# Norms taken k-tile by k-tile, and a gated unit of three rounded products, in a hybrid decoder step

**Trace summary.** The page is one execution under the profiler, slowest core; times in us unless marked ns, Lnnn a source line. Parts: engine busy times, 40 slices in busy tenths (PEclk is TensorE's granted clock), DMA queues, the critical chain, the costliest instruction groups (busy, mean ns, idle before and its releaser), DMA issues.

```text
span 1814.7 us, 24242 instructions
## 1 busy us (share of the span) xinstructions
PE 1634.4 (90%) x9531; PEld 1203.1 (66%) x9531; DVE 981.0 (54%) x1032; ACT 760.7 (42%) x684; POOL 225.0 (12%) x170
## 2 busy tenths in 40 slices
PE   6799788887999999787966999999999999999994
PEld 4577555664777677655745777777777777777773
DVE  1572274442000000453124888888788888878887
ACT  1342113211111100302114767777767677677773
POOL 0002142003992000100001000000000000000020
PEclk7899888998999999777986999999999999999997
DMA  9437574229634234154436899999999999999993
GB/s 264 144 111 267 186 232 163 70 81 350 242 103 139 88 118 142 49 187 147 148 116 230 290 388 347 356 375 332 365 323 383 318 381 341 371 357 345 379 324 106
DMA packets 241286, 438.08 MB, mean 241 GB/s; under 512 B 18869, under 2 KB 163014, under 8 KB 240968
## 3 DMA queue, kind: packets, MB, share of 16 engines
q1 hardware_dynamic: 224278, 404.71, 63.2%
q10 hardware_dynamic: 14226, 20.22, 3.2%
q0 software_dynamic: 2720, 12.26, 2.0%
HBM read 411.13 MB, written 26.02 MB: 241 GB/s over the span
## 4 chain that ended last, share of the span: by engine, by line
issue 44%; PE 42%; DVE 5%; DMA 5%; ACT 1%; POOL 1%; SPq 0%; POOLq 0%; DVEq 0%; ACTq 0%
PE PS L777 11%; PE PS L802 5%; PE PS L568 4%; PE PS L926 4%; DMA ring<-in_ada_w 3%; PE PS L605 2%; PE PS L761 2%; DVE arena L1402 2%; PE PS L520 2%; PE PS L681 2%; PE PS L551 1%; PE PS L650 1%; PE PS L532 1%; PE PS L845 1%; PE PS L665 1%
## 5 line engine op out<-in xcount | busy, mean ns | idle before, releaser
L1010 PE MATMUL PS<-exact 128*112 128x512 f32 (+1 forms) x3360 | 759.8, 384 | 28.2 <-DVE exact L1402 28.2
L1010 PEld LDWEIGHTS PS<-exact 128*112 128x112 f32 x3360 | 563.6, 176 | 206.6 <-DVE exact L1402 39.2
L1402 DVE TENSOR_TENSOR exact<-arena,exact 128x2048 fp32r<-128x2048 f32 (+1 forms) x160 | 346.6, 2182 | 75.9 <-ACT exact L1328 74.9
L1328 ACT ACTIVATE exact<-arena 128x2048 fp32r<-128x2048 f32 (+1 forms) x160 | 292.4, 1833 | 131.9 <-PE PS L1010 131.9
L1402 DVE TENSOR_TENSOR exact<-ring,exact 128x2048 fp32r<-128x2048 f32 (+3 forms) x128 | 255.7, 2009 | 67.0 <-ACT exact L1328 66.8
L1328 ACT ACTIVATE exact<-ring 128x2048 fp32r<-128x2048 f32 (+2 forms) x128 | 216.6, 1706 | 58.6 <-PE PS L1010 58.5
L777 PE MATMUL PS<-xh,ring 128*128 128x320 f32 x704 | 192.4, 437 | 9.8 <-DVE xh L1426 9.8
L777 PEld LDWEIGHTS PS<-xh,ring 128*128 128x128 f32 x704 | 135.2, 192 | 67.0 <-DVE xh L1426 10.3
L1402 DVE TENSOR_TENSOR arena<-arena 128x512 f32<-128x512 f32 (+10 forms) x155 | 101.1, 689 | 42.2 <-PE PS L734 19.1
L1955 POOL TENSOR_TENSOR exact<-ring,exact 128x256 fp32r<-128x256 f32 x8 | 20.6, 2581 | 726.8 <-ACT exact L1328 726.8
L1402 DVE TENSOR_TENSOR arena<-work,PS 128x320 f32 x22 | 10.7, 488 | 182.3 <-PE PS L777 182.3
(11 more groups left out here) (240 smaller groups left out, 1341.1 us busy)
## 6 DMA issues: line engine op xcount, KB each, us to landing
arena<-in_moe_w_in SPq DMA_DIRECT2D x80, 1024.0 KB, 7.1
ring<-in_ada_w SPq DMA_DIRECT2D x48, 1024.0 KB, 7.0
ring<-in_moe_w_in SPq DMA_DIRECT2D x48, 1024.0 KB, 7.2
arena<-in_moe_w_out SPq DMA_DIRECT2D x48, 1024.0 KB, 7.4
ring<-in_moe_w_out SPq DMA_DIRECT2D x32, 1024.0 KB, 7.6
arena<-in_moe_w_in SPq DMA_DIRECT2D x32, 768.0 KB, 6.1
ring<-in_moe_w_in SPq DMA_DIRECT2D x32, 768.0 KB, 4.7
ring<-in_ffn_w_in SPq DMA_DIRECT2D x22, 1024.0 KB, 7.0
```

The source lines that it names most:

```text
L1010: last = pe.matmul(out, a[x], w[y], start=first and m == 0, stop=end and m == 2)
L1328: A(wparts[0][:, j % HRING, 0:n], eslab(j)[:, 0:n], ACT.Copy).then_inc(sem("rounded"), 1)
L1402: return V.tensor_tensor(out, a, b, op)
```

**Starting point.**

| what | value |
|---|---|
| PE (TensorE products) busy | 1634.4 us, 90% |
| DVE (VectorE) busy | 981.0 us, 54% |
| ACT (ScalarE) busy | 760.7 us, 42% |
| mean granted TensorE clock | 0.934 of full |
| L1328 rounding of a 128x2048 slab (ACT), mean | 1833 ns |
| L1402 subtraction for the rest of a slab (DVE), mean | 2182 ns |
| L1415 reciprocal 128x320 (DVE), ahead of the dense gate | 2.17 us |
| a 1 MB slab of the modulation weights, issue to landing, median | 7.0 us |
| the last HGRN2 output product ends, by the chain that ended last | 418.42 us |
| the last bias of the first modulation (DVE) starts | 42.33 us |

**Computes.**

```python
def _rmsnorm(x, w):
    y = xf * lax.rsqrt(jnp.mean(xf * xf, axis=-1, keepdims=True) + NORM_EPS)
    return (y * w.astype(jnp.float32)).astype(x.dtype)
...
        h = _rmsnorm(x, norm_w[layer, 0]) * (1.0 + sc1) + sh1
        # layer 0: HGRN2 recurrence; layer 1: S5 state space
        x = x + g1 * m
        h = _rmsnorm(x, norm_w[layer, 1]) * (1.0 + sc2) + sh2
        # layer 0: dense SwiGLU (FF 2816); layer 1: top-2-of-8 SwiGLU experts
        x = x + g2 * f
...
    # end of the S5 mixer, the gated unit: w_glu is 1024 x 2048
    z = jax.nn.gelu(y).astype(h.dtype)
    za, zb = jnp.split(z @ w_glu, 2, axis=-1)
    return za * jax.nn.sigmoid(zb), xs_re[-1], xs_im[-1]
```

**Patch.** All four norms inside the trunk are taken tile by tile. ScalarE squares a k-tile as soon as its residual is done, TensorE adds its sum product between the following matmuls, and VectorE scales tile by tile while ScalarE adds the shift of the prompt tokens; a k-tile is announced when its shift is added. The first norm's square, sum and root move among the first modulation products. The gated unit splits z and the slabs into a rounded part (ScalarE) and a rest (VectorE) and adds three fp32r products; its slabs come in the order b, a. The S5 Toeplitz block moves ahead of the last tile of the dense output product. Cut to its core:

```diff
+        with nc.sbuf_tensor("xh", [P, 2 * KT * T], F32) as xh:
+            pass
+        xr = sb("xr", [P, 2 * KT * T], F32R)
...
+        zparts = [exact[:, x0:x0 + KT * T].rearrange("p (k t) -> p k t", k=KT), xr[:, KT * T:].rearrange("p (k t) -> p k t", k=KT)]
...
+        def glu_bank(pair, m, sub):
+            return 4 * (pair % 2) + (sub if m else 2 * (1 - sub))
...
-            with sp.Fori(0, 2) as i:
-                for j in range(4):
-                    put(s_glu + j, gw[:, :, bass.ds(i * 512 + (j % 2) * D + (j // 2) * 256, 256)], more=i * 4)
+            for j in range(8):
+                at = (1 - j % 2) * D + (j // 2) * 256
+                put(s_glu + j, gw[:, :, at:at + 256])
...
+            norms = [1]
             for q in pairs0:
                 mod_rows(q, 0, q % 2)
                 mod_rows(q, 1, q % 2)
+                if q == 0:
+                    pe.wait_ge(sem("squares"), 1)
+                    for k in range(KT):
+                        last = pe.matmul(PS[:, 7, 0:T], const[:, C_ONE:C_ONE + P], hT[:, k, :],
+                                         start=(k == 0), stop=(k == KT - 1))
+                    last.then_inc(sem("sum_psum"), 1)
                 if q:
...
             mod_turn(pairs0[-1], 6)
-            pe.wait_ge(sem("mod_ready"), len(pairs0))
...
+            def add_square(dt, bank):
+                at = 1 + KT * (norms[0] - 1) + dt
+                pe.wait_ge(sem("squares"), at + 1)
+                pe.matmul(PS[:, bank, 0:T], const[:, C_ONE:C_ONE + P], sqbuf[norms[0]][:, dt % 2, :],
+                          start=(dt == 0), stop=(dt == KT - 1), skip_group_check=True).then_inc(sem("sum_psum"), 1)
+                if dt == KT - 1:
...
                     for k in range(KT):
+                        if s == 0 and h == 0:
+                            normed(k)
                         last = pe.matmul(PS[:, h % 4, 0:T],
...
                     if dt % 2 == 0 and k == 0:
                         last.then_inc(slab_credit, 1)
                 last.then_inc(sem("hout_psum"), 1)
-            norm()
-            normed()
+                if dt:
+                    add_square(dt - 1, 5)
+            add_square(KT - 1, 5)
...
-            with pe.Fori(0, 4) as i:
+            def toeplitz():
+                for j in range(CH):
+                    for k in range(KT):
+                        at = (j % 2) * 256 + 32 * k
+                        for a in range(2):
+                            for q in range(0, P, 32):
+                                last = pe.matmul(PS[q:q + 32, 5 + j // 2, at:at + 32], bexp[a][:, k, q:q + 32],
+                                                 cpow[j][a][:, k, q:q + 32], start=(a == 0), stop=(a == 1), skip_group_check=True)
+                last.then_inc(sem("toep_psum"), 1)
+            pe.wait_ge(sem("fin_credit"), 2 + FT)
+            for i in range(4):
                 for c in range(2):
+                    if (i, c) == (3, 1):
+                        pe.wait_ge(sem("tables_ready"), 1)
+                        toeplitz()
                     n = s_fout + 2 * c
                     pe.wait_ge(sem("fout_credit"), i * 2 + c + 1)
...
                     last.then_inc(sem("fout_psum"), 1)
+                    if i or c:
+                        add_square(2 * i + c - 1, 7)
...
-                    arrived(n + 1, i)
-                    for sub in range(2):
-                        pe.wait_ge(sem("glu_credit"), i * 4 + pr * 2 + sub + 1)
-                        for m in (1, 0):
-                            for k in range(KT):
-                                last = pe.matmul(PS[:, 2 * sub + m, 0:T],
-                                                 ring[:, (n + m) % RING, k * 256 + sub * P:k * 256 + sub * P + P],
-                                                 hT[:, k, :], start=(k == 0), stop=(k == KT - 1))
-                                if sub == 0 and m == 1 and k == 0:
-                                    last.then_inc(slab_credit, 2)
-                            last.then_inc(sem("glu_b_psum" if m else "glu_a_psum"), 1)
-            norm()
-            normed()
+            pe.wait_ge(sem("fout_ready"), 1)
+            for j in range(8):
+                pair, m = j // 2, 1 - j % 2
+                pe.wait_ge(sem("glu_rounded"), j + 1)
+                for sub in range(2):
+                    if pair >= 2:
+                        pe.wait_ge(sem("glu_credit"), 2 * (pair - 1) + sub + 1)
+                    if (m, sub) == (0, 1):
+                        pe.wait_ge(sem("sigmoid_ready"), 2 * pair + 1)
+                    out = PS[:, glu_bank(pair, m, sub), 0:T]
+                    for x, (w, z) in enumerate(((0, 0), (0, 1), (1, 0))):
+                        if x == 1 and j == 0 and sub == 0:
+                            pe.wait_ge(sem("z_rest"), KT)
+                        if x == 2 and sub == 0:
+                            pe.wait_ge(sem("glu_rest"), j + 1)
+                        for k in range(KT):
+                            at = k * 256 + sub * P
+                            last = pe.matmul(out, wparts[w][:, j % HRING, at:at + P], zparts[z][:, k, :],
+                                             start=(x == 0 and k == 0), stop=(x == 2 and k == KT - 1))
+                    last.then_inc(sem("glu_b_psum" if m else "glu_a_psum"), 1)
+                if m and pair:
+                    add_square(2 * pair - 2, 7)
+                    add_square(2 * pair - 1, 7)
+            add_square(KT - 2, 7)
+            add_square(KT - 1, 7)
             pe.sem_inc(sem("expert_credit"), 2)
             pe.wait_ge(sem("ld_late"), 48)
+            normed(KT - 1)
...
-            def norm():
+            def squares(dt, done, count):
+                at = 1 + KT * (norms[0] - 1) + dt
+                act.wait_ge(sem(done), count + dt + 1)
+                if dt >= 2:
+                    act.wait_ge(sem("sum_psum"), at - 1)
+                A(sqbuf[norms[0]][:, dt % 2, :], xT[:, dt, :], ACT.Square).then_inc(sem("squares"), 1)
+            def rooted(bank):
+                act.wait_ge(sem("sum_psum"), 1 + KT * norms[0])
+                A(root[:], PS[:, bank, 0:T], ACT.Sqrt, bias=epst[:, 0:1], scale=1.0 / D).then_inc(sem("root_ready"), 1)
                 norms[0] += 1
-                if norms[0] == 1:
-                    act.wait_ge(sem("x_turned"), 6)
-                else:
-                    act.wait_ge(sem("x_ready"), norms[0] - 1)
-                A(hT[:], xT[:], ACT.Square).then_inc(sem("squares"), 1)
-                act.wait_ge(sem("sum_psum"), norms[0])
-                act.wait_ge(sem("zeros"), 1)
-                A(root[:], PS[:, 7, 0:T], ACT.Sqrt, bias=epst[:, 0:1], scale=1.0 / D).then_inc(sem("root_ready"), 1)
+            def shifted(shift):
+                for k in range(KT):
+                    act.wait_ge(sem("scaled"), KT * (norms[0] - 1) + k + 1)
+                    A(hT[:, k, 0:NP], hT[:, k, 0:NP], ACT.Identity, bias=shift[:, k, 0:1]).then_inc(sem("h_ready"), 1)
...
-            norm()
+            for dt in range(KT):
+                squares(dt, "hout_read", 0)
+            rooted(5)
+            shifted(layer_mod(0, 3))
...
                 for k in range(2 * s, 2 * s + 2):
                     act.wait_ge(sem("y5_read"), k + 1)
-                    A(hT[:, k, :], hT[:, k, :], ACT.Gelu_apprx_tanh).then_inc(sem("z_ready"), 1)
+                    step(A(hT[:, k, :], hT[:, k, :], ACT.Gelu_apprx_tanh))
+            def z_rounded(s):
+                for k in range(2 * s, 2 * s + 2):
+                    A(zparts[0][:, k, :], hT[:, k, :], ACT.Copy).then_inc(sem("z_ready"), 1)
+            def glu_round(j):
+                n = s_glu + j
+                act.wait_ge(slab_in[n % RING], (n // RING + 1) * 16)
+                if j >= HRING:
+                    act.wait_ge(sem("glu_b_psum" if (j - HRING) % 2 == 0 else "glu_a_psum"), (j - HRING) // 2 * 2 + 2)
...
+            act.wait_ge(sem("xs_ready"), 4)
+            for s in range(3):
+                z_rounded(s)
+            for j in range(HRING - 1):
+                glu_round(j)
             act.wait_ge(sem("fin_psum"), 1)
...
             gelus(3)
-            with act.Fori(0, 4) as i:
-                for c in range(2):
-                    act.wait_ge(sem("glu_b_psum"), i * 2 + c + 1)
-                    A(acts[:, c, :], PS[:, 2 * c + 1, 0:T], ACT.Sigmoid).then_inc(sem("sigmoid_ready"), 1)
-            norm()
+            z_rounded(3)
+            glu_round(HRING - 1)
+            for j in range(8):
+                if j % 2 == 0:
+                    for sub in range(2):
+                        dt = j + sub
+                        act.wait_ge(sem("glu_b_psum"), dt + 1)
+                        if dt >= 2:
+                            act.wait_ge(sem("glu_credit"), 2 + dt - 1)
+                        A(acts[:, sub, :], PS[:, glu_bank(j // 2, 1, sub), 0:T], ACT.Sigmoid).then_inc(sem("sigmoid_ready"), 1)
+                    if j:
```

(155 more changed lines are left out.)

6 lines of the change are left out of this document (removed).

**Effect.** Change in run time: -1.4%.

The changed kernel took 1786.8 us in the median of four runs (1778.9 to 1792.2), the kernel before 1812.3 (1810.4 to 1814.1): a ratio of 0.9856, 95% interval 0.981 to 0.9902, so 25.5 us or 1.4% faster. The profiled execution of the changed kernel took 1778.9 us with a span of 1777.1, against 1816.6 and 1814.7 before.

What follows compares the result with a forecast made beforehand. The prediction took TensorE as last to be waited for at five places: 7 + 5 + 5 + 7 + 15 = 39 us won if weight loads stay hidden, near 20 if not. It centred on 1774 us, range 1758 to 1793.

Steps and rivals of the forecast that it cites:

- First norm: Ahead of the first projection product: sum and root come early, TensorE starts near 51 us, about 7 us won.
- Second norm: Ahead of the dense gate product: some 8 us stay, plus 4 us of sums between products, about 7 us won.
- Third norm: Hides under turned powers that still have to be copied, while the Toeplitz block only moves: about 5 us won.
- Unit: Gated unit: 256 fp32 instructions in 70.85 us become 384 rounded ones in 53 us, start 2 us later, about 15 won.
- The pace of a 320-column rounded product: In the gated unit: half the time of a 277 ns fp32 instruction, 139 ns.
- the 2 us that rounding ahead of the last Gelu was to cost: Gated unit's start: delayed about 2 us, since ScalarE's extra rounding sits ahead of the last Gelu.
- The fear that weight loads set the pace: Gated unit: at 190 ns a load, 384 take 73 us, nothing won there, sum near 20 us; one chance in three.
- Last norm: Behind the gated unit, ahead of the router: some 12 us plus 4 of sums replace 21, about 5 us won.
- the rounding limits nothing: Gated unit: a slab's 1.8 us rounding and 2.2 us subtraction fit under its 6.6 us of products; neither engine limits.

Runs made afterwards that it cites:

- the second trace: The changed kernel run once more with no edit, beside the kernel before: 1783.1 us (1780.3 to 1786.8), ratio 0.9853.

**Why the prediction was right, and where its steps were not.**

The forecast was 1774 us, 37 below before; the kernel came out 25.5 below in the first runs and 28.3 in the second. Direction, range and the two main sources were right; the size was too large, by 9 to 12 us.

**The cause of the outcome.** Two things carry it. Tiled norms alone, with the gated unit in fp32, brought the kernel from 1811.4 to 1791.4 us; three rounded products alone, with whole norms, to 1797.3; both to 1783.1. In the traces the norms' part is the first (from 56.9 and 59.2 us down to 46.3 to 49.6 for the first projection product) and the second (55.9 to 47.9 us from the HGRN2 output product to the dense gate product, the same in all four traces that have it). The unit's part is 70.85 us of fp32 products against 56.60 of rounded ones; 1.6 us of this are the clock, since the traced launch of before began the unit at a granted clock of 0.66 and the same fp32 products took 69.2 us at 1.00 in the kernel with tiled norms alone.

**First norm: forecast 7 us, measured 7 to 13.** The mechanism held: the sum now runs while the modulation slabs still arrive, and the first projection slab, issued at 43.4 us and awaited for 6.1 us more, sets the start (49.6 us; 51 forecast). In the second trace the slab was issued at 40.6 us and the start was 46.3, so the spread is that of the loads ahead. More can't come from the norm here.

**Second norm: forecast 7, measured 8.0.** It was foreseen that only the last tile's chain stays exposed and that the sums pass into the stretch of products ahead. From the last output product to the dense gate product it is 8.2 us (19.4 before, of which the scaling was 6.9, not 6.7); the output product itself, with its sums between, is 3.2 us longer.

**Third norm: forecast 5, measured nothing. This step failed.** It held that scaling tile by tile would let the S5 stage begin earlier while the Toeplitz block, products that need no norm, only moved. But in its old place the block was cover: before, TensorE ran it from 740.2 to 753.2 us while VectorE scaled until 749.0. Moved ahead, it takes nearly the same time (11.7 to 12.5 us) in front of the last output tile. The S5 stage began 315.3 us behind the first dense gate product before, and 313.5, 315.4 and 315.7 us behind it in three traces with tiled norms and the block ahead. With the block put back it began 4.7 us earlier than before (310.6, one trace): the gain that was forecast was there, and the move gave it up. Yet with the block put back the stretch from the dense gate product to the unit took 423.7 us (420.9 and 423.6 with it ahead, 420.6 before) and the kernel 1785.6. Two things took the gain again there. One was not in the forecast and came with the change: ScalarE reads the block's result later than before, and TensorE waits 2.5 us for it (2.5 to 3.5 in all four traces with tiled norms, nothing in the two without). The other is the clock: the next stretch, with the modulation products, took 20.9 us at a granted clock of 0.58, where before it took 16.6 at 0.81. Why it fell there stays open, and no run has the old order of ScalarE's copies with tiled norms.

**Unit: forecast 15, measured 14.3 to 15.1.** The pace of a 320-column rounded product was put at 139 ns, half of an fp32 instruction, and is 147.4 (384 in 56.60 us at a granted clock of 1.00), so 3 us less; the 277 ns of the fp32 instruction held some half-clock time too, at 1.00 it is 270. Against it the 2 us that rounding ahead of the last Gelu was to cost did not appear (419.6 us up to the unit in the kernel with the unit alone, 420.6 before). The fear that weight loads set the pace, one chance in three, did not come true: they are shown with 188 ns each and still hide behind products 147 ns apart. The Trainium skill, page "TensorE: Matmul & The Clock Gate", section "Wait — 56ns, not 53.3ns?", has back-to-back products start N / 2.4 GHz plus about 2.5 ns apart once warm; by that rule 320 columns would take 136 ns, an estimate from the page. The trace has 147.4, and the measurement decides.

**Last norm: forecast 5, measured 0.6 beside the rounded unit. This step failed too.** The forecast let 12 us and 4 us of sums replace 21. With both parts the unit and the wait behind it take 75.9 us; with the rounded unit and a whole norm, 76.5. The wait behind the unit did shrink, from 19.9 us (911.4 to 931.3) to 11.6 (901.0 to 912.6). But the unit itself grew from 56.6 to 64.3 us, since TensorE now takes the sums between its products and stops for late squares: 7.7 us given back of 8.3. Three pairs of sums fall inside the unit at 1.34 us each, 4.0 us as forecast; ahead of them TensorE idles 1.4, 1.4 and 0.9 us until ScalarE has squared, 3.7 us that were not in the forecast. The two longer waits are those where a slab's rounding and subtraction stand ahead of the residuals in ScalarE's and VectorE's order (1.92 and 2.30 us in the chain from 851 us); where no slab is left to round, and everywhere in the fp32 unit, the wait is 0.9, for the second sigmoid and the square behind it. So the forecast's sentence that the rounding limits nothing, as its 1.8 and 2.2 us fit into a slab's products, held for the products and not for the squares behind it. With fp32 products the same tiling won 4.2 us in the traces (91.6 to 87.4), but 2.5 of these are the clock of the traced launch of before (1.6 in the products, 0.9 in the sum behind them); the 1.7 left exceed the 0.6 by the longer waits. The forecast charged the sums but not the waits.

**The rest.** Terms as measured in the traces, 9.6 + 8.0 + 0 + 15.1 + 0.6, make 33 us; 2.5 of the 15.1 are the clock of the traced launch of before, as said. The traced pair shows 37.6, the other 4 being the stretch from the projection to the output product, 318.3 us in place of 322.7 with TensorE busy 282.5 us in place of 287.1 for about as many products. That length came in two of four traces with the norms tiled, and the second trace of the changed kernel had 323.1. The medians show 25.5 and 28.3, so some 5 us more are inside the spread. Two launches of the changed kernel took 1791 and 1792 us at a mean granted clock of 0.936 and 0.937, six took 1779 to 1787 at 0.939 to 0.944; none of the slower two was traced, so which stretch lost its clock there stays open.

The table load ahead of the root lies on the shortened chain: 1.28 us at 902.9 us behind the last square, and the root begins 0.02 us after its end. The Trainium skill, page "ScalarE: Activation LUTs", section "What ACT_TABLE_LOAD costs", states about 1283 ns for the load, with which the trace agrees, and about 1380 ns of drain for each switch, of which this place shows nothing.

**What to carry to other kernels.**

Before a block of independent work is moved away from behind a norm, look at what it covers: the Toeplitz block ran for 13 us beside the third norm, and with it moved ahead the next stage began 0 to 2 us earlier, with it in place 4.7. When such a block moves, move the reading of its result with it: TensorE waited 2.5 to 3.5 us for a copy that had been done in time before. Where sums are put between products, look at what stands ahead of the squares in the order of their engine and of the engine that feeds it: TensorE waited 0.9 us a pair, and 1.4 where a slab's rounding and subtraction came first. Before a saving is read from two traces, compare the granted clock of the stretch in both: 2.5 of 4.2 us at the last norm were clock. And measure two parts alone before adding up their savings, over more than one trace of each, since here a single pair of traces overstated the gain by 12 us.

**What the runs showed of the hardware.**

Three rounded products are cheaper than one fp32 product of the same shape: 3 x 147.4 = 442 ns against 2 instructions of 269, 538 ns, at 128 weight columns and 320 moving ones, both at a granted clock of 1.00. The profile's 188 ns for a weight load is no bound on the pace of products.

The same product instructions went at two speeds in two traces of one kernel. Between 195 and 260 us the granted clock was 0.87 in one and 0.76 in the other; it lay at the lower of its two levels (0.50, which is 1.2 of 2.4 GHz) from 204 to 214 us in the first and from 202 to 218.6 in the second, and 32 instructions behind 216 us took 1.86 and 3.22 us. Ahead of the fall TensorE had idled in pieces of at most 1.5 us in the first trace and 2.4 in the second, for modulation slabs and for ScalarE; no run separates what made the lower stretch longer. That stage was 4.8 us longer in the second trace, in a kernel that had not changed.

VectorE beside GpSimd: the 32 scalings of a 128x256 tile took 0.48 us in the median, and the longest, beside a GpSimd instruction of 3.73 us, 3.85.
